# Grouping the first projection's loads in 4 KB rows and moving the edge products behind the own products

### Which function is being tuned?

```python
u = rms_norm(h, mix_norm_g[l])
proj = u @ w_in[l]
q_a, k_a, v_a, q_g, k_g, v_g, r_g, z_g = jnp.split(proj, SPLIT_POINTS, axis=-1)
...
h = h + jnp.concatenate([att, o_g], axis=-1) @ w_out[l]
u = rms_norm(h, ffn_norm_g[l])
h = h + (jax.nn.silu(u @ w_ffn_gate[l]) * (u @ w_ffn_up[l])) @ w_ffn_down[l]
...
return rms_norm(h[:, CHUNK:], final_norm_g)
```

### What does the change do?

A1 has two single blocks in place of four, and three double ones (k = 2,3; 4,5; 6,7). The own features of k = 4 to 7 come in one transfer of 512 KB in place of two of 256 KB. The edge features come in one transfer of 320 KB, queued behind all of A1's weights, and are split in one piece. TensorE computes all own products of A1 first and then all edge products.

```diff
-A1_SINGLE = 4
+A1_SINGLE = 2
+X_PIECES = 3
 A1_UNITS = A1_SINGLE + (KT - A1_SINGLE) // 2
...
+    def own_cols(piece):
+        return slice(0, 1024) if piece == 2 else slice(512 * piece, 512 * piece + 512)
...
         sp.dma_start(raw[0][:, 0:512 + 3 * KT], dram["first_unit"]).then_inc(raw_in[0], 16)
         load_own_feat(0)
         load_unit(INDEX["A1", 1])
-        load_edge_feat(0)
         load_own_feat(1)
         load_unit(INDEX["A1", 2])
+        load_own_feat(2)
         load_unit(INDEX["A1", 3])
-        load_own_feat(2)
         load_unit(INDEX["A1", 4])
-        load_edge_feat(1)
-        load_own_feat(3)
-        load_unit(INDEX["A1", 5])
+        sp.dma_start(raw_f[TILES][:, 0:KT * EDGE], dram["edge_feat"]).then_inc(f_in[TILES], 16)
         load_unit(INDEX["Q", 0])
...
# ScalarE (prep_hi_*), and VectorE (prep_lo_*) in the same order
         split()
-        prep_hi_edge(0)
         prep_hi_own(1)
+        split()
+        prep_hi_own(2)
         split(2)
-        prep_hi_own(2)
-        split()
-        prep_hi_edge(1)
-        prep_hi_own(3)
-        split()
+        prep_hi_edge()
         split(until=("Q", 2))
...
# TensorE
         first_own()
-        own("A1", 1, B[0:2], a1_mm, (0, 1))
-        own("A1", 0, B[0:2], a1_mm, (2,))
-        own("A1", 1, B[0:2], a1_mm, (2,))
-        for u_ in range(2, A1_UNITS):
+        for u_ in range(1, A1_UNITS):
             own("A1", u_, B[0:2], a1_mm, (0, 1))
+        for u_ in range(A1_UNITS):
             own("A1", u_, B[0:2], a1_mm, (2,))
```

More of the change, by code:

```diff
@@ L312, in program @@
     g_final_in, x_own_in = sem("g_final_in"), sem("x_own_in")
-    f_first_in = [sem(f"f_first_in{i}") for i in range(2)]
+    f_first_in = sem("f_first_in")
     f_in, t_in = [sem(f"f_in{i}") for i in range(FEAT_SLOTS)], [sem(f"t_in{i}") for i in range(3)]
     init, gate_w_ok, pad_ok, later_ok = sem("init"), sem("gate_w_ok"), sem("pad_ok"), sem("later_ok")
-    x_first_ok, f_edge_in, e_hi_ok, e_lo_ok = (sem(n) for n in ("x_first_ok", "f_edge_in", "e_hi_ok", "e_lo_ok"))
+    x_first_ok, e_hi_ok, e_lo_ok = (sem(n) for n in ("x_first_ok", "e_hi_ok", "e_lo_ok"))
     x_hi_ok, x_lo_ok, x_sq, t_hi_ok, t_lo_ok = (sem(n) for n in ("x_hi_ok", "x_lo_ok", "x_sq", "t_hi_ok", "t_lo_ok"))
@@ L374, in x_count @@
     def x_count(pi):
-        return KT // 2 + pi - TILES
+        return X_PIECES + pi - TILES
     TWO = TILES + 3
@@ L407, in load_own_feat @@
         def load_own_feat(piece):
-            b, c = piece // 2, slice(512 * (piece % 2), 512 * (piece % 2) + 512)
-            sp.dma_start(raw_f[b][:, c], dram["own_feat"][piece]).then_inc((f_in if piece % 2 else f_first_in)[b], 16)
+            if piece == 2:
+                sp.dma_start(raw_f[1][:, :], dram["own_late"]).then_inc(f_in[1], 16)
+                return
+            sp.dma_start(raw_f[0][:, 512 * piece:512 * piece + 512], dram["own_feat"][piece]).then_inc(
+                f_in[0] if piece else f_first_in, 16)
         def load_feat(pi):
             if pi == FEAT_SLOTS + TILES:
-                sp.wait_ge(e_lo_ok, 2)
+                sp.wait_ge(e_lo_ok, 1)
             elif pi >= FEAT_SLOTS:
                 before = pi - FEAT_SLOTS
-                sp.wait_ge(x_lo_ok, 2 * before + 2 if before < TILES else x_count(before))
+                sp.wait_ge(x_lo_ok, before + 2 if before < TILES else x_count(before))
             sp.dma_start(raw_f[pi % FEAT_SLOTS][:, :], x_source(pi, "feat")).then_inc(f_in[pi % FEAT_SLOTS], 16)
@@ L428, in load_tok @@
             sp.dma_start(raw_t[b][:, :], x_source(pi, "tok")).then_inc(t_in[b], 16)
-        def load_edge_feat(half):
-            c = edge_cols(half)
-            sp.dma_start(raw_f[TILES][:, c], dram["edge_feat"][:, c]).then_inc(f_edge_in if half == 0 else f_in[TILES], 16)
         sp.dma_start(raw[0][:, 0:512 + 3 * KT], dram["first_unit"]).then_inc(raw_in[0], 16)
@@ L496, in sync @@
         sp.wait_ge(y_out, 16 * 2 * TILES)
-    def edge_cols(half):
-        w = KT // 2 * EDGE
-        return slice(w * half, w * half + w)
     def rotate(eng, done, i, x, heads, table, scratch, rows=P):
@@ L623, in prep_hi_own, with prep_hi_edge @@
         def prep_hi_own(piece):
-            b = piece // 2
-            act.wait_ge((f_in if piece % 2 else f_first_in)[b], 16)
-            c = 512 * (piece % 2)
+            b, c = piece // 2, own_cols(piece)
+            act.wait_ge(f_first_in if piece == 0 else f_in[b], 16)
             if piece == 0:
                 act.activation(x_hi[b][:, 0:256], raw_f[b][:, 0:256], ACT.Copy).then_inc(x_first_ok, 1)
[L629 to L638, removed]
+                c = slice(256, 512)
+            act.activation(x_hi[b][:, c], raw_f[b][:, c], ACT.Copy).then_inc(x_hi_ok, 1)
+        def prep_hi_edge():
+            act.wait_ge(f_in[TILES], 16)
+            c = slice(0, KT * EDGE)
             act.activation(x_hi[TILES][:, c], raw_f[TILES][:, c], ACT.Copy).then_inc(e_hi_ok, 1)
@@ L1037, in prep_lo_own, with prep_lo_edge @@
             dve.tensor_tensor(x_lo[b][:, c], raw_f[b][:, c], x_hi[b][:, c].bitcast(F32), ALU.subtract).then_inc(x_lo_ok, 1)
-        def prep_lo_edge(half):
-            dve.wait_ge(e_hi_ok, half + 1)
-            c = edge_cols(half)
+        def prep_lo_edge():
+            dve.wait_ge(e_hi_ok, 1)
+            c = slice(0, KT * EDGE)
             e = dve.tensor_tensor(x_lo[TILES][:, c], raw_f[TILES][:, c], x_hi[TILES][:, c].bitcast(F32), ALU.subtract)
@@ L1203, in vector @@
         split()
-        prep_lo_edge(0)
         prep_lo_own(1)
+        split()
+        prep_lo_own(2)
         split(2)
[L1207 to L1211, removed]
+        prep_lo_edge()
         split(until=("Q", 2))
@@ L1537, in own @@
                         if x < TILES:
-                            pe.wait_ge(x_lo_ok, k // 2 + 1)
+                            pe.wait_ge(x_lo_ok, min(k // 2, X_PIECES - 1) + 1)
                         else:
-                            pe.wait_ge(e_lo_ok, k // (KT // 2) + 1)
+                            pe.wait_ge(e_lo_ok, 1)
                     w_hi, _ = unit_weights((part, u), o, width)
@@ L2136, in layouts @@
         rope = table[META + start:META + start + OWN].reshape(TILES, P, 96)
-        cores.append({**shared, "own_tok": own, "own_feat": own_feat, "pre_tok": np.concatenate([early, edge[None]]),
+        cores.append({**shared, "own_tok": own, "own_feat": own_feat[0:2], "own_late": np.concatenate([*own_feat[2:4]], 1), "pre_tok": np.concatenate([early, edge[None]]),
                       "pre_feat": turned(early), "edge_feat": edge_feat,
```

### What did one profiled run look like?

How to read it: one execution, slowest core, us unless ns; L and a number is a source line. 1 busy time by engine, 2 the same in 40 slices (tenths; PEclk the granted TensorE clock), 3 DMA queues, 4 the chain that set the end, 5 groups by cost and what they waited for, 6 DMA issues and landing times.

```text
span 393.5 us, 7190 instructions; the slowest of 8 cores (391.9 to 393.5 us)
## 1 busy us (share of the span) xinstructions
PE 381.2 (97%) x2731; PEld 351.5 (89%) x2731; DVE 280.0 (71%) x518; ACT 259.7 (66%) x499; POOL 18.7 (5%) x44
## 2 busy tenths in 40 slices
PE   4999999999999999999999999999999999999994
PEld 2888787899999999989689999999999998888883
DVE  3657956488998999989785787757667676544335
ACT  4779759799998898585566776646474657344214
POOL 0011000023111021000000000000000000000000
PEclk9999999999999999999999999999999999999999
DMA  8999940087665563326443676757645585975002
GB/s 202 312 311 310 331 147 0 2 260 277 213 193 189 208 234 107 146 72 209 152 158 108 214 239 192 245 182 213 207 162 191 180 250 195 272 231 188 0 2 107
DMA packets 21747, 72.93 MB, mean 185 GB/s; under 512 B 2416, under 2 KB 3408, under 8 KB 21712
## 3 DMA queue, kind: packets, MB, share of 16 engines
q1 hardware_dynamic: 21424, 72.07, 56.9%
q10 hardware_dynamic: 288, 0.39, 0.3%
HBM read 71.40 MB, written 1.05 MB: 184 GB/s over the span
## 4 chain that ended last, share of the span: by engine, by line
PE 93%; DVE 2%; DMA 2%; ACT 1%; issue 1%; SPq 0%; DVEq 0%; ACTq 0%
PE bank L1936 10%; PE bank L1934 10%; PE bank L1935 10%; PE bank L1982 5%; PE bank L1981 5%; PE bank L1983 5%; PE bank L1503 4%; PE bank L1505 4%; PE bank L1504 4%; PE bank L1543 4%; PE bank L1544 4%; PE bank L1554 4%; PE bank L1705 3%; PE bank L1707 3%; PE bank L1706 3%; DMA raw<-w_in 2%
## 5 line engine op out<-in xcount | busy, mean ns | idle before, releaser
L1015 DVE SCALAR_TENSOR_TENSOR wl<-raw,gains,wh 128x512 fp32r<-128x512 f32 (+1 forms) x127 | 91.9, 779 | 17.4 <-ACT wh L615 17.2
L615 ACT ACTIVATE wh<-raw,gains 128x512 fp32r<-128x512 f32 (+1 forms) x127 | 85.6, 740 | 18.3 <-DMA raw<-w_gu 7.5
L1934 PE MATMUL bank<-ht_hi,wh 128*128 128x256 f32 x352 | 97.4, 277 | 0.1
L1935 PE MATMUL bank<-ht_lo,wh 128*128 128x256 f32 x352 | 97.2, 276 | 0.0
L1936 PE MATMUL bank<-ht_hi,wl 128*128 128x256 f32 x352 | 97.2, 276 | 0.0
L1934 PEld LDWEIGHTS bank<-ht_hi,wh 128*128 128x128 f32 x352 | 66.1, 188 | 0.5 <-issue 0.5
L1935 PEld LDWEIGHTS bank<-ht_lo,wh 128*128 128x128 f32 x352 | 66.1, 188 | 0.0
L1936 PEld LDWEIGHTS bank<-ht_hi,wl 128*128 128x128 f32 x352 | 66.1, 188 | 0.0
L1013 DVE TENSOR_TENSOR wl<-raw,wh 128x1024 fp32r<-128x1024 f32 x22 | 26.7, 1224 | 21.2 <-ACT wh L613 21.2
L613 ACT ACTIVATE wh<-raw 128x1024 fp32r<-128x1024 f32 x22 | 23.0, 1058 | 25.8 <-PE bank L1983 17.3
L1503 PE MATMUL bank<-kz_hi,p_hi 128*128 128x272 f32 x120 | 35.9, 299 | 0.1
(11 more groups left out here) (253 smaller groups left out, 795.9 us busy)
## 6 DMA issues: line engine op xcount, KB each, us to landing
raw<-w_gu SPq DMA_DIRECT2D x44, 512.0 KB, 5.4
raw<-w_down SPq DMA_DIRECT2D x22, 512.0 KB, 5.0
raw_t<-pre_tok SPq DMA_DIRECT2D x16, 512.0 KB, 5.1
raw_f<-pre_feat SPq DMA_DIRECT2D x15, 512.0 KB, 6.7
raw<-w_in SPq DMA_DIRECT2D x14, 512.0 KB, 9.0
raw<-w_out SPq DMA_DIRECT2D x8, 512.0 KB, 4.2
home<-w_in SPq DMA_DIRECT2D x4, 512.0 KB, 9.7
home<-w_kz SPq DMA_DIRECT2D x4, 272.0 KB, 10.0
```

Of the source, the lines that this page charges most:

```text
L615: e = act.activation(hi[:, o:o + w], src[:, o:o + w], ACT.Copy, scale=g)
L1015: e = dve.scalar_tensor_tensor(out=lo[:, c], in0=src[:, c], scalar=g, in1=hi[:, c].bitcast(F32), op0=ALU.mult, op1=ALU.subtract)
L1934: pe.matmul(out, w_hi, hi, start=k == 0 and m % 2 == 0, stop=False)
L1935: pe.matmul(out, w_hi, lo, start=False, stop=False)
```

### How long did it take before?

| | |
|---|---|
| median of 3 runs | 396.01 us (395.26 to 396.05) |
| the profiled execution's own time | 395.28 us |
| its span | 393.5 us on the slowest core; 391.9 to 393.5 over the eight |
| TensorE busy | 381.2 us, 97% of the span |
| VectorE, ScalarE busy | 71%, 66% |
| TensorE busy from 5.00 to 8.50 us | 2.90 us |
| TensorE busy from 8.50 to 13.00 us | 4.49 us |
| TensorE busy from 13.00 to 16.00 us | 3.00 us |
| DMA share, and rate, from 8.50 to 13.00 us | 0.95, 279 GB/s |

### What was expected?

The prediction took TensorE to bound the stretch (93% of the chain of waits). Gaps of 0.65 and 0.2 us less 0.35 us gave +0.5 us, so 396.5 us, range 395.3 to 398.2 us.

### Faster or slower?

The edit hardly moved the run time (+0.32%).

| | before | after |
|---|---|---|
| median of 22 runs | 395.81 us | 397.20 us |
| ratio after to before | | 1.0032, 95% interval 1.0018 to 1.0045 |
| the profiled execution's own time | 395.28 us | 397.13 us |
| its span on the slowest core | 393.5 us | 395.2 us |
| spans of the eight cores | 391.9 to 393.5 us | 392.8 to 395.2 us |

By the ratio the change costs 0.0032 x 395.81 = 1.3 us, with an interval of 0.7 to 1.8 us. The forecast was +0.5 us (396.5 us), within a range of 395.3 to 398.2 us. A few runs in which one die ran at a clearly lower granted clock (one of the changed kernel took 415.19 us) are left out of every ratio, interval and mean over runs.

What follows compares the result with a forecast made beforehand.

Steps and rivals of the forecast that it cites:

- three outcomes: Chances for the whole kernel's time: faster by over 0.2% 0.14, within 0.2% 0.52, slower by over 0.2% 0.34.
- the edge products had filled waiting for weights: In A1 before, at 11.24 us, TensorE turned to edge products while blocks 2 and 3 were being rounded.
- the wait before block k=1: TensorE's only idle time before 8.51 us, 0.55 us, ended by ScalarE's rounding; block keeps place and size, so not removable.
- there was little to win: Where the change acts, TensorE runs without a gap after 8.51 us; only 0.55 us idle before, which stays.
- a gap of 0.65 us: After k=1 ends near 11.24 us, TensorE waits for the double block, landed about 10.55 us and rounded by 11.9 us.
- a wait ahead of k=4,5: Next double block rounded near 15.1 us, just as TensorE comes free: at most 0.2 us more.
- took back 0.35 us: First gap falls where 512-column products start every 0.455 us, edge products move to the 0.228 us stretch: about -0.35 us.
- The sum was formed by gaps: Over the first projection: 0.65 + 0.2 - 0.35 = +0.5 us, passed to the end since nothing later is lighter.
- a gap that postpones the fast pace: Larger-loss case: the gap delays TensorE's fast pace by one or two microseconds, costing about half that again, 397.5 us.

### Why was the prediction right in direction and too small?

The kernel became 1.3 us slower (ratio 1.0032, interval 1.0018 to 1.0045), and the main cause is that the edge products, 24 narrow matmuls, were put behind the last weight block. With that reordering alone the kernel before took 397.44 us, ratio 1.0037; with the edge products and features put back to their places, and all the rest of the change kept, it took 395.98 us, ratio 1.0006. With the edge products last, TensorE has nothing to do while it waits for the blocks k=2,3 and k=4,5, and the work that used to fill these waits comes behind them. Of the forecast's three outcomes the one it held likeliest, within 0.2% (0.52), did not come; slower by over 0.2% had 0.34.

- The prediction said that the edge products had filled waiting for weights. Right. Between its first product and the first product of the next projection, Q, TensorE was idle for 0.19 us before and for 1.77 us after, as the mean over the eight cores of one profile (called the mean core from here on) and counting stretches of 0.15 us or more.
- It said that the wait before block k=1, 0.55 us, can't be removed, and that there was little to win. The second half was right: after the change no core begins Q before 22.4 us, where the mean of before was 21.8 us. But the 0.55 us was a matter of the one core it was read from (there the block's rounding began at 7.74 us and TensorE's first product with it at 8.51 us, which the prediction took for the block's arrival); no other core of before stood idle there, and after the change the longest such wait is 0.10 us.
- It said that a gap of 0.65 us opens ahead of the double block k=2,3. The size was off: 0.96 us on the mean core, 1.79 us at most. The double block landed earlier than estimated (at 9.97 us on average, against 10.55 us), but TensorE was ready for it earlier still.
- It allowed 0.2 us for a wait ahead of k=4,5. Mis-sized, and the largest error in a gap: 0.82 us on average, and over 1.1 us on three cores. The block landed at 13.97 us on average, close to what the bytes gave; but TensorE, at its fast pace since 8.4 to 11.7 us, had finished k=2,3 long before.
- It took back 0.35 us, since the gap would fall in the slow stretch, where idle time loses half as much work. This step failed. The rows it was read from are those of the slowest core of before, and this core was the odd one: its matmuls kept the slow spacing (0.43 us) until about 13.3 us, while on the other seven the fast spacing (0.23 us) began between 8.1 and 11.6 us. In the changed kernel it began between 8.4 and 11.7 us. Of the six cores with a gap ahead of k=2,3 five had reached the fast pace before it, and all gaps ahead of k=4,5 lay in the fast stretch, so that most of the idle time cost its full length. Nothing came back: on the mean core of the two profiles the matmuls at the slow spacing took 2.3 us longer than they would have at the fast one, before and after alike.
- The sum was formed by gaps, +0.5 us. The way of counting was right; its terms were too small. If one takes the distance from each matmul's start to the next and subtracts the usual distance at its pace, TensorE waited 0.9 us on the mean core before and 2.6 us after. These 1.7 us more, and a first product that came 0.22 us later (5.47 against 5.25 us, which no run ties to the change), make up the 1.95 us by which Q began later in the profiles. Seen from the other end: the own products were done at the same time as before (20.96 against 21.11 us), and behind them stood 2.81 us of edge products instead of 0.70 us. But these are two single executions. By the spans of all cores in 40 runs of before and 21 of after the mean core lost 1.03 us, so that on average about half of the 2.1 us moved was made up by earlier own products; the time of the slowest core rose by 1.3 us.
- For a larger loss it named a gap that postpones the fast pace. What came was the reverse order: a fast pace that was lost again. In the profile of after it happened on core 4, the last one to begin Q. Its timeline and windows:

```profile
9.64 0.62 PE L1540 MATMUL bank<-wl,x_hi 128*128 128x512 f32 x2
12.05 0.50 PE L1529 MATMUL bank<-wh,x_hi 128*128 128x512 f32 x1 [1.79 <-ACT wh L612]
...
13.18 0.63 PE L1530 MATMUL bank<-wh,x_lo 128*128 128x512 f32 x1
...
16.73 0.39 PE L1530 MATMUL bank<-wh,x_lo 128*128 128x512 f32 x1
```

```profile
12.00:13.00 1.00, 0.95 (x3) 0.81 (x4) 0.97 (x2) 0.68 (x1) 0.00 (x0) 0.73 0.98 364
13.00:15.00 2.00, 2.00 (x6) 1.52 (x6) 1.64 (x2) 0.45 (x2) 0.00 (x0) 0.50 1.01 295
15.00:16.00 1.00, 1.00 (x4) 0.80 (x3) 0.00 (x0) 1.00 (x2) 0.00 (x0) 0.57 0.91 362
```

Before 12 us this core had the fast spacing. Then it stood idle for 1.79 us, and from about 12.5 to about 15.9 us the granted clock was at 0.50 (1.2 GHz); the matmul record lasts 0.63 us there, and about 0.39 us again from 16 us on. This is what the Trainium skill, page "TensorE: Matmul & The Clock Gate", section "HAM oscillation — how this bites in real kernels", tells of a wait for DMA between bursts of matmuls: the next burst starts at half rate. The traces here agree but for the instant: in three of the profiled kernels, after gaps of 1.79, 2.52 and 1.82 us, the clock fell 0.4 to 0.8 us after the next burst had begun; but gaps of 1.65 and 1.82 us on two other cores of the changed kernel weren't followed by it.

It isn't the main cause, but it is a part of the loss, since one core is enough to set the time. Of the 56 cores in the seven profiles these three are the only ones whose granted clock, averaged over the whole span, lies under 0.995 (0.991, 0.994, 0.994), so the same sign can be looked for in the runs. With the edge products last, 18 of 47 runs have such a core (8 of 21 of the changed kernel); with the edge products between the blocks, 1 of 62, and none of the 40 of the kernel before. The 13 runs of the changed kernel without one have a median of 396.75 us, 1.0 us above the 395.74 us of those 40; the 8 with one have 397.91 us. All 21 together have 397.13 us, so about 0.4 us of the loss goes with the lost clock and about 1.0 us with the waits alone. That is an estimate: undisturbed cores read 0.995 to 0.999, so that a fall can escape this sign, and no experiment separated the two.

The other parts of the change weigh little. The double block alone took 396.08 us (ratio 1.0002, interval 0.9989 to 1.0015), although it opens a gap of about 1 us; by the spans of its 10 runs the mean core is 0.25 us later than before. Taking it out of the changed kernel didn't bring the time back (1.0051, by three runs). Letting TensorE start on the first half of each double block, in the changed kernel, cut the idle time from 1.77 to 0.38 us and gave 396.58 us, still slower than before (1.0030, interval 1.0010 to 1.0049).

What stays open: how much of the 1.3 us would be left if no core lost its clock, and why the kernel with blocks handed over by halves is slower than before with hardly any idle time. Nor was it tried what the later edge load does without the later edge products.

### What carries over to other kernels?

Where an engine consumes blocks at the pace at which they arrive, work whose data is already there is filler, and here its place was between the blocks. Moving it behind the last block turns filled time into waiting, and the end moves out by up to its full length: of 2.1 us moved, the mean core lost 1.5 us with the reordering alone and 1.0 us with the whole change. So bound such a move by "last arrival plus all that stands behind it" before counting gaps. Read the stretch on all cores, not on the slowest alone: here that core began Q 1.6 us behind the mean of the other seven, and a term of the sum hung on its pace. And hold a profile against the spans of the other runs before a difference between two profiles is called the size of an effect.

### What did the runs show of the hardware?

- The instant at which the matmul spacing goes from 0.43 to 0.23 us differed by more than 5 us between the cores of one execution of the kernel before (8.1 to 13.3 us), while the cores' first products lay within 1 us (4.9 to 5.8 us). The granted clock reads 1.00 through this stretch, so that only the spacing shows it. The Trainium skill, page "TensorE: Matmul & The Clock Gate", section "What's actually happening", says that the number of slow matmuls at the start varies from run to run; here it varies from core to core within one execution as well, from 6 on core 7 to 20 on core 2.
- Between 8 and 24 us the loads ran at a DMA share of 0.98 to 1.02 and at 298 to 324 GB/s on all cores of both kernels. More rows of 4 KB didn't bring more bytes in this stretch: 298 to 323 GB/s over the eight cores after, 315 to 324 before. Only one block's worth of the loads, 512 KB, changed its row size, so this is a weak test.
